# Two blocks of a gated mixer on one core: value projections in passes of 512 outputs, two slots to a pair of PSUM banks

## The chip, the cores and the metric

The kernel runs on 1 core of one Trainium2 chip. The metric is the device time of one execution in microseconds (us). The engines go by these names: PE (TensorE, matmuls), PEld (its weight loads), DVE (VectorE), ACT (ScalarE), SP (SyncE, which issues the loads).

## The reference, cut to what matters

Two different transformer blocks run one after the other on 256 tokens of 1024 channels. Each has a norm, one wide projection that is cut into parts, three mixers on these parts, gates, an output projection, and a feed-forward part. Everything is float32.

```python
def first_block(x, ...):
    h = rmsnorm(x, norm_mix_pre)
    gq, gk, gv, gg1, gr, pu, mq, mk, mv, gates = jnp.split(h @ w_in, splits, axis=-1)
    ya = gla_mixer(gq, gk, gv, gg1, gr, ...) @ w_branch_a      # gated scan, values gv
    yb = pool_mixer(pu, ...) @ w_branch_b
    yc = moba_mixer(mq, mk, mv) @ w_branch_c                   # attention, values mv
    ...
def second_block(x, ...):
    h = rmsnorm_2(x, norm1_g)
    hg_q, hg_f, hg_i, hg_g, ml_qk, ml_v, ml_if, ml_o, mb_z, mb_xbc, mb_dt, gate_pre = jnp.split(h @ w_in, split_at, axis=-1)
    o_hg = hgrn2_scan(silu(hg_q), log_f, hg_i)                 # gated scan, values hg_i
    h_ml = mlstm_scan(q_m, k_m, ml_v, i_pre, log_f_m)          # values ml_v
    ...
```

The change touches the projections `gv`, `mv` (512 outputs each), `hg_i` and `ml_v` (1024 each). They are the ones whose result is wanted with tokens on the partitions, because a scan or an attention sums over tokens with them.

## The kernel before, in words

All large weights lie in one stream in memory, cut into 170 slots of 128x2048 (1 MB). A ring of three buffers (`RING = 3`) holds them. For slot p SP loads `raw`; ACT rounds it to `whi` (`split_hi`, line 273); DVE forms the rest `wlo = raw - whi` (`split_lo`, line 280); PE multiplies. A float32 product is made of three passes of rounded operands: high by high, high by low, low by high (`three_passes`, line 285). The activations stand as `XH` and `XL` in the same way, [128, 8, 256]: channels on partitions, 8 groups of channels, 256 tokens.

A slot of the projections holds 256 output columns of all 1024 inputs. Its result fills one PSUM bank, `pp[p % 3]`, [128, 512]. There are two forms. Form B keeps the weights in the array (stationary) and streams the 256 tokens through; the outputs end on the partitions. Form A does the reverse: it keeps `XH` or `XL` of 128 tokens in the array and streams 256 weight columns; the tokens end on the partitions. Either takes 2 halves x 8 groups x 3 passes = 48 passes of 256 columns.

`PAIRS1` and `PAIRS2` list the slots of the two blocks in order: (form, kind of evacuation, place in the buffer `P`, argument). Form A stands at slots 4 and 5 (`gv`), 10 and 11 (`mv`) of block 1, and in block 2 at BLK2+8, 9, 12 and 13 (`hg_i`) and BLK2+20 to 23 (`ml_v`). ACT empties these banks with one copy of 128x512 (kind `copyA`, line 380).

Each engine has its own instruction queue, and the work of the mixers is interleaved with the slots by hand. `Stream.go` advances a queue by one slot. For PE, a turn p waits until slot p-3's bank is empty (`taken(p - RING)` counts the evacuations), then for `wlo` of slot p, and then issues the passes. For ACT and DVE, a turn p first splits the weights of slot p+2 (`ahead`), which needs slot p-1's passes to be done as the buffer is used again, and then empties the bank of slot p-1 (`evac`):

```python
self.ahead(p)
if p > self.first:
    self.evac(p - 1)
```

The gated scan (`gated_pe`, `gated_act`, `gated_dve`) runs three times (r = 0 in block 1, r = 1 and 2 in block 2). It has nine levels of scores. At a level PE waits for DVE's factors of the level before (`gated_z_ready`), issues one slot (for the levels in `LEVEL_SLOTS`), and then the scores (line 780 and its neighbours). ACT makes the exponentials of a level, copies some of the scores and takes one turn at the end of the level (`st.go`). DVE multiplies (lines 954 and 955), masks scores in (line 931) and takes its turn. In the first scan PE issues one further slot at level 0. Behind the levels PE multiplies the scores by the values (lines 788 and 789), ACT copies and squares the result (lines 867 and 869) and takes a turn, PE issues a slot meanwhile and sums the squares (line 794); a root, a reciprocal, another slot and a spread of it over partitions (line 800) end the scan.

Of the kernel before, what the change touches and what calls it, by code (L numbers as in the profile page):

```python
# [32 lines left out]
ACT = mybir.ActivationFunctionType  # L33
# [5 lines left out]
KT = D // 128  # L39
FF = 2816  # L40
FT = FF // 128
PW = 2048
EPS = 1e-6
NEG = -1e30
RING = 3
# [3 lines left out]
GQ, GK, GR, GV = 0, 2, 4, 8  # L49
MQ, MK, MV = 12, 16, 20  # L50
PU, GATE1 = 24, 28
HQ, HFG, HI, HG, HK = 0, 8, 16, 24, 48
LQ, LK, LV, LO = 32, 36, 40, 24
# [11 lines left out]
PAIRS1 = (  # L65
    [("B", "copy", GQ, 0.125)] + [("B", "copy", GK, 1.0)]
    + [("B", "copy", GR + 2 * j, 1.0) for j in range(2)]
    + [("A", "copyA", GV + j, 2) for j in range(2)]
    + [("B", "copy", MQ + 2 * j, 0.125) for j in range(2)]
    + [("B", "copy", MK + 2 * j, 1.0) for j in range(2)]  # L70
    + [("A", "copyA", MV + j, 2) for j in range(2)]
    + [("B", "copy", PU + 2 * j, 1.0) for j in range(2)]
    + [("B", "tanh", GATE1 + 2 * j, 0.5) for j in range(12)]
    + [("BR1", "mix1", j, 0) for j in range(6)]
# [5 lines left out]
LAST_O = _order.rindex("o")  # L80
PAIRS2 = (
    [("B", "copy", at + 2 * j, 1.0) for half in ((0, 1), (2, 3)) for at in (HFG, HQ) for j in half]
    + [("A", "copyA", at + j, 4) if at == HI else ("B", "copy", at + 2 * j, 1.0)
       for half in ((0, 1), (2, 3)) for at in (HI, HG) for j in half]
    + [("B", "conv", LQ + 2 * j, 2 * j) for j in range(4)]
    + [("A", "copyA", LV + j, 4) for j in range(4)]
    + [("B", "conv", XS + 2 * j, 8 + 2 * j) if what == "x" else ("B", "tanh", LO + 2 * j, 0.5) for what, j in SSD_ORDER]
    + [("B", "copy", XZ + 2 * j, 1.0) for j in range(4)]
    + [("B", "tanh", GATE2[0] + 2 * j, 0.5) for j in range(4)]
# [12 lines left out]
PAIR = dict(enumerate(PAIRS1)) | {BLK2 + n: s for n, s in enumerate(PAIRS2)}  # L102
# [11 lines left out]
def taken(p):  # L114

    who = {"copy": "act_taken", "tanh": "act_taken", "copyA": "act_taken", "none": None}.get(PAIR[p][1], "dve_taken")
    act = ("copy", "tanh", "copyA")
    return who, sum((PAIR[x][1] in act) == (who == "act_taken") for x in PAIR if x <= p and PAIR[x][1] != "none")
# [53 lines left out]
def program(nc, ctx, stream, xt, cols, consts, masks, g1w, g2w, poolw, rows_w, rows, gains, out):  # L172
# [5 lines left out]
    def S(name):  # L178
        if name not in sems:
            sems[name] = ctx.enter_context(nc.semaphore(name))  # L180
        return sems[name]
# [10 lines left out]
    Y = sb("Y", [128, 32, T], F32R)  # L192

    U = nc.alloc_sbuf_tensor_at("U", [128, 16, T], F32, offset=y_at + 16 * T * 4)
    P = sb("P", [128, POOL_TILES, T])
# [14 lines left out]
    pp = [ctx.enter_context(nc.psum_tensor(f"pp{i}", [128, 512], F32)) for i in range(RING)]  # L210
# [3 lines left out]
    hi_ready, lo_ready, pair_done = (S(n) for n in ("hi_ready", "lo_ready", "pair_done"))  # L214
# [89 lines left out]
    def pair_matmuls(pe, p, slot, form, rewrite=None):  # L304

        pe.wait_ge(lo_ready, p + 1)
        if rewrite is not None:
            first_pair(pe, slot, rewrite)
            return
        w = [t[:, slot, :] for t in (whi, wlo)]  # L310
        if form == "BR1":
            q = p - (FFN1 - 10)
            for g in range(4):
                br = (4 * q + g) % 3
                dst = (pp[slot][:, g * 256:g * 256 + 256] if g < 2
                       else bank(slot)[:, (g - 2) * 256:(g - 2) * 256 + 256])
                for k in range(4):
                    y = [Y[:, 8 * part + br * 4 + k if br < 2 else 16 + 8 * part + k, :] for part in range(2)]
                    at = (g * 4 + k) * 128
                    done = three_passes(pe, dst, [u[:, at:at + 128] for u in w], y, k == 0, k == 3)  # L320
            done.then_inc(pair_done, 1)
            return
        x = [XH, XL]
        base = 0
        if form in ("Y0", "Y1"):
            x, base = None, 16 * (form == "Y1")
        for half in range(2):
            for k in range(KT):
                dst = pp[slot][:, half * 256:half * 256 + 256]
                if form == "A":  # L330
                    lhs = [u[:, k, half * 128:half * 128 + 128] for u in x]
                    rhs = [u[:, k * 256:k * 256 + 256] for u in w]
                else:
                    at = k * 256 + half * 128
                    lhs = [u[:, at:at + 128] for u in w]
                    rhs = ([u[:, k, :] for u in x] if x else [Y[:, base + 8 * part + k, :] for part in range(2)])
                done = three_passes(pe, dst, lhs, rhs, k == 0, k == KT - 1)
        done.then_inc(pair_done, 1)

# [27 lines left out]
    def evac_act(act, p, spec):  # L367

        form, kind, at, arg = spec
        ps = pp[p % RING]  # L370
        if kind in ("copy", "tanh", "copyA", "conv"):
            act.wait_ge(pair_done, p + 1)
        if kind == "copy":
            act.activation(P[:, at:at + 2, :], ps[:, :].rearrange("p (a t) -> p a t", a=2), ACT.Copy,
                           scale=arg).then_inc(S("act_taken"), 1)
        elif kind == "tanh":
            act.activation(P[:, at:at + 2, :], ps[:, :].rearrange("p (a t) -> p a t", a=2), ACT.Tanh,
                           scale=arg).then_inc(S("act_taken"), 1)
        elif kind == "copyA":
            act.activation(P[:, at:at + arg + 1:arg, :], ps[:, :].rearrange("p (a t) -> p a t", a=2),  # L380
                           ACT.Copy).then_inc(S("act_taken"), 1)
        elif kind == "conv":
            for h in range(2):
                act.activation(P[:, at + h, :], ps[:, h * 256:h * 256 + 256], ACT.Identity,
                               bias=col("conv_b", arg + h), scale=col("conv_w", 72 + arg + h)).then_inc(conv_started, 1)
# [1494 lines left out]
def weight_stream(i):  # L1880
    s = np.empty((NPAIRS, 128, PW), np.float32)
    n = 0

    def put(a):
        nonlocal n
        s[n] = a
        n += 1

    def span(w, start, width):
        for c in range(start, start + width, 256):  # L1890
            put(pair_columns(w, slice(c, c + 256)))

    def tokens(w):
        for kh in range(2):
            for c in range(2):
                put(w[kh * 512:kh * 512 + 512, c * 512:c * 512 + 512].reshape(4, 128, 512).transpose(1, 0, 2).reshape(128, PW))

    w = i["w_in"][0]
    q, k, v, g1, r, u, mq, mk, mv, gates = np.cumsum([0, 256, 256, 512, 16, 512, 512, 512, 512, 512]).tolist()
    for start, width in ((q, 256), (k, 256), (r, 512), (v, 512), (mq, 512), (mk, 512), (mv, 512), (u, 512), (gates, 3072)):  # L1900
        span(w, start, width)
    branches = [i[f"w_branch_{x}"][0] for x in "abc"]
    for j in range(6):
        groups = [divmod(4 * j + g, 3) for g in range(4)]
        put(np.concatenate([branches[br][:, m * 128:m * 128 + 128].reshape(4, 128, 128).transpose(1, 0, 2).reshape(128, 512)
                            for m, br in groups], 1))
    tokens(i["w_out"][0])

    def ffn(gate, up, down):
        def one(g):  # L1910
            put(np.concatenate([gate[:, g * 128:g * 128 + 128].reshape(KT, 128, 128),
                                up[:, g * 128:g * 128 + 128].reshape(KT, 128, 128)], 2).transpose(1, 0, 2).reshape(128, PW))

        def two(j):
            put(down[j * 256:j * 256 + 256].reshape(2, 128, 1024).transpose(1, 0, 2).reshape(128, PW))

        one(0)
        one(1)
        for j in range(1, FT // 2):
            one(2 * j)  # L1920
            one(2 * j + 1)
            two(j - 1)
        two(FT // 2 - 1)

    ffn(i["ffn_w_gate"][0], i["ffn_w_up"][0], i["ffn_w_down"][0])
    w = i["w_in_2"][0]
    hq, hf, hi, hg, lqk, lv, lif, lo, z, xbc, dt, gates = np.cumsum(
        [0, 1024, 1024, 1024, 1024, 1024, 1024, 8, 1024, 1024, 2048, 16]).tolist()
    for start, width in (*((at + 512 * half, 512) for half in range(2) for at in (hf, hq)),
                         *((at + 512 * half, 512) for half in range(2) for at in (hi, hg)), (lqk, 1024), (lv, 1024),  # L1930
                         *(((xbc if what == "x" else lo) + 256 * j, 256) for what, j in SSD_ORDER), (z, 1024)):
        span(w, start, width)
    for b, name in enumerate(("w_br_hg_2", "w_br_ml_2", "w_br_mb_2")):
        span(w, gates + 1024 * b, 1024)
        span(i[name][0], 0, 1024)
    tokens(i["w_out_2"][0])
    up = i["w_up_2"][0]
    ffn(up[:, :FF], up[:, FF:], i["w_down_2"][0])
    assert n == NPAIRS, n
    return s  # L1940
# [49 lines left out]
```

## Time and profile before

| | |
|---|---|
| median of 3 runs | 1216.92 us (1215.71 to 1219.74) |
| the profiled execution's own time | 1219.77 us |
| its span, first to last instruction | 1218.0 us |
| PE busy | 1145.1 us, 94% |
| DVE busy | 778.6 us, 64% |
| ACT busy | 604.4 us, 50% |
| mean granted PE clock | 0.977 of full speed |
| weights loaded | 170 slots of 1 MB |

The span is the time between the first and the last instruction of one profiled execution; the time lies 1.77 us above it. Matmuls are pipelined, so that the length of one matmul in a view is longer than the time it takes of PE's queue; the latter is seen between the starts of neighbours. The granted clock is the share of full speed that PE was given; of its two levels, 1.0 is 2.4 GHz and 0.5 is 1.2 GHz.

### The profile page before, as it was taken

What the parts mean: (1) busy time and instruction counts of PE and PEld (TensorE: products, weight loads), DVE (VectorE), ACT (ScalarE), POOL (GpSimd) and SP (SyncE); (2) the same over time, 40 slices, a digit from 0 to 9 for tenths busy, and PEclk for the clock granted to TensorE, in tenths of its full rate; (3) what the DMA queues carried; (4) which work ended last, traced back from release to release, by engine and by line L of the source; (5) the groups of instructions that cost most, each with busy time, mean ns of one, the idle gap of its engine ahead of it and who ended that gap; (6) DMA issues with size and microseconds to landing.
All of it is one profiled execution on the core that took longest, in us unless ns stands there. A gap on an engine that the chain in (4) does not pass through costs nothing. (4 is left out here: it accounts for less than half of the span.)

```text
span 1218.0 us, 20514 instructions
## 1 busy us (share of the span) xinstructions
PE 1145.1 (94%) x8388; PEld 1068.7 (88%) x8388; DVE 778.6 (64%) x980; ACT 604.4 (50%) x778; POOL 0.2 (0%) x4
## 2 busy tenths in 40 slices
PE   6998999998999998989999899899998999999997
PEld 5988799987999997889898798898998798999996
DVE  6256566676555565677788544864556666777775
ACT  5454544446443435667454435545444545545553
POOL 0000000000000000000000000000000000000000
PEclk9999899999999998999999999898999999999999
DMA  8433344454555552444233133352444255555550
GB/s 303 159 105 104 138 139 156 156 184 170 181 201 172 190 189 104 146 166 139 101 127 119 70 139 138 105 173 82 162 142 168 102 181 189 195 182 175 198 178 35
DMA packets 26959, 184.69 MB, mean 152 GB/s; under 512 B 3064, under 2 KB 3592, under 8 KB 5128
## 3 DMA queue, kind: packets, MB, share of 16 engines
q1 hardware_dynamic: 26312, 181.81, 42.7%
q10 hardware_dynamic: 576, 1.85, 0.5%
q8 instruction: 55, 0.90, 0.3%
q14 instruction: 16, 0.13, 0.0%
HBM read 182.60 MB, written 1.05 MB: 151 GB/s over the span
## 5 line engine op out<-in xcount | busy, mean ns | idle before, releaser
L280 DVE TENSOR_TENSOR wlo<-raw,whi 128x2048 fp32r<-128x2048 f32 x170 | 388.9, 2291 | 236.1 <-ACT whi L273 232.1
L285 PE MATMUL pp<-XH,whi 128*128 128x256 f32 x1696 | 489.0, 288 | 13.2 <-DVE HF L955 8.0
L285 PE MATMUL pp<-XL,whi 128*128 128x256 f32 x1696 | 483.9, 285 | 0.0
L285 PE MATMUL pp<-XH,wlo 128*128 128x256 f32 x1696 | 483.8, 285 | 0.0
L273 ACT ACTIVATE whi<-raw 128x2048 fp32r<-128x2048 f32 x170 | 323.6, 1909 | 66.4 <-PE pp L285 48.5
L285 PEld LDWEIGHTS pp<-XH,whi 128*128 128x128 f32 x1696 | 329.9, 194 | 22.9 <-DVE HF L955 8.7
L285 PEld LDWEIGHTS pp<-XL,whi 128*128 128x128 f32 x1696 | 329.7, 194 | 0.8
L285 PEld LDWEIGHTS pp<-XH,wlo 128*128 128x128 f32 x1696 | 329.5, 194 | 0.0
L285 PE MATMUL pp<-Y,whi 128*128 128x256 f32 x480 | 87.0, 283 | 0.0
L1547 ACT ACTIVATE Y<-P 128x256 fp32r<-128x256 f32 x44 | 18.4, 418 | 132.7 <-DVE P L1580 132.7
L285 PEld LDWEIGHTS pp<-Y,whi 128*128 128x128 f32 x480 | 75.3, 192 | 0.0
L1493 PE MATMUL pm<-whi,Y 128*128 128x512 f32 x176 | 68.8, 391 | 0.2 <-DVE Y L1570 0.2
L1494 PE MATMUL pm<-wlo,Y 128*128 128x512 f32 x176 | 68.7, 390 | 0.0
L1495 PE MATMUL pm<-whi,Y 128*128 128x512 f32 x176 | 68.5, 389 | 0.0
L285 PE MATMUL pp<-Y,wlo 128*128 128x256 f32 x240 | 67.9, 283 | 0.0
L285 PE MATMUL pp<-whi,XH 128*128 128x256 f32 x192 | 55.3, 288 | 2.2 <-DVE HF L955 1.5
L285 PE MATMUL pp<-wlo,XH 128*128 128x256 f32 x192 | 54.3, 283 | 0.0
L285 PE MATMUL pp<-whi,XL 128*128 128x256 f32 x192 | 54.3, 283 | 0.0
L1564 DVE SCALAR_TENSOR_TENSOR P<-pp,PC,P 128x255 f32<-128x255 f32 (+1 forms) x88 | 36.4, 476 | 25.4 <-ACT P L1538 25.4
L285 PEld LDWEIGHTS pp<-Y,wlo 128*128 128x128 f32 x240 | 46.0, 192 | 0.0
L285 PEld LDWEIGHTS pp<-whi,XH 128*128 128x128 f32 x192 | 36.8, 192 | 3.5 <-DVE HF L955 1.9
L1495 PEld LDWEIGHTS pm<-whi,Y 128*128 128x128 f32 x176 | 33.0, 188 | 7.1
(302 smaller groups left out, 1360.0 us busy)
## 6 DMA issues: line engine op xcount, KB each, us to landing
raw<-stream SPq DMA_DIRECT2D x170, 1024.0 KB, 4.9
P<-gains ACTq DMA_DIRECT2D x3, 512.0 KB, 3.5
X<-xt SPq DMA_DIRECT2D x2, 512.0 KB, 4.7
out<-P SPq DMA_DIRECT2D x4, 256.0 KB, 2.3
C<-consts SPq DMA_DIRECT2D x1, 761.5 KB, 12.9
P<-rows_w ACTq DMA_DIRECT2D x1, 272.0 KB, 2.8
U<-poolw SPq DMA_DIRECT2D x1, 256.0 KB, 11.8
PC<-cols SPq DMA_DIRECT2D x1, 177.0 KB, 5.6
```

Of the source, the lines that this page charges most:

```text
L273: act.activation(whi[:, slot, :], raw[:, slot, :], ACT.Copy).then_inc(hi_ready, 1)
L280: dve.tensor_tensor(wlo[:, slot, :], raw[:, slot, :], whi[:, slot, :].bitcast(F32), ALU.subtract).then_inc(lo_ready, 1)
L285: done = pe.matmul(dst, a, b, start=first and n == 0, stop=last and n == 2, **kw)
L1493: pe.matmul(dst, Y[:, y, t], whi[:, slot, at:at + 512], start=first, stop=False, skip_group_check=True)
L1494: pe.matmul(dst, Y[:, y, t], wlo[:, slot, at:at + 512], start=False, stop=False, skip_group_check=True)
L1495: return pe.matmul(dst, Y[:, 4 + y, t], whi[:, slot, at:at + 512], start=False, stop=last, skip_group_check=True)
L1547: act.activation(Y[:, par, :], pr, ACT.Copy).then_inc(S("hidden_hi"), 1)
L1564: i = dve.scalar_tensor_tensor(c[:, lag:], src[:, 0:256 - lag], fcol("ffn_conv_w", g + (44 * k + off)), c[:, lag:], ALU.mult, ALU.add)
```

## The change

Two slots now share the work of 512 output columns. The first slot, form `W0`, holds the first 512 of the 1024 inputs, the second, `W1`, the other 512 inputs, each for the same 512 outputs. A slot keeps 128 tokens of one input group in the array and streams 512 weight columns: 2 token halves x 4 groups x 3 passes = 24 passes. Token half 0 is summed in one bank and half 1 in another: for W0 of slot p these are `pp[p % 3]` and `pp[(p + 1) % 3]`, and W1 adds into the same two. W0 therefore also waits for the evacuation of slot p-2, whose bank is its second. ACT does nothing for W0 and makes two copies of 128x512 for W1, one out of each bank. The stream holds the weights in the new order. `token_passes` (lines 360 to 365) was there before, for the output projections.

```diff
-    + [("A", "copyA", GV + j, 2) for j in range(2)]
+    + [("W0", "copyA", GV, 2), ("W1", "copyA", GV, 2)]
...
-    + [("A", "copyA", MV + j, 2) for j in range(2)]
+    + [("W0", "copyA", MV, 2), ("W1", "copyA", MV, 2)]
...
-    + [("A", "copyA", at + j, 4) if at == HI else ("B", "copy", at + 2 * j, 1.0)
+    + [(f"W{j % 2}", "copyA", at + j // 2 * 2, 4) if at == HI else ("B", "copy", at + 2 * j, 1.0)
...
-    + [("A", "copyA", LV + j, 4) for j in range(4)]
+    + [(f"W{j % 2}", "copyA", LV + j // 2 * 2, 4) for j in range(4)]
...
+        if form in ("W0", "W1"):
+            kh = int(form == "W1")
+            if kh == 0 and p - 2 in PAIR:
+
+                who, n = taken(p - 2)
+                pe.wait_ge(S(who), n)
+            for half in range(2):
+                for kq in range(4):
+                    k = 4 * kh + kq
+                    done = token_passes(pe, pp[(p - kh + half) % RING][:, :], slot, k, half, kq * 512, k == 0, k == KT - 1)
+            done.then_inc(pair_done, 1)
+            return
...
-                if form == "A":
-                    lhs = [u[:, k, half * 128:half * 128 + 128] for u in x]
-                    rhs = [u[:, k * 256:k * 256 + 256] for u in w]
-                else:
...
+        if form == "W0":
+            return
...
         elif kind == "copyA":
-            act.activation(P[:, at:at + arg + 1:arg, :], ps[:, :].rearrange("p (a t) -> p a t", a=2),
-                           ACT.Copy).then_inc(S("act_taken"), 1)
+            for half in range(2):
+                act.activation(words(at + arg * half, 0, 512), pp[(p - 1 + half) % RING][:, :], ACT.Copy).then_inc(S("act_taken"), 1)
...
+    def values(w, start, width):
+        for c in range(start, start + width, 512):
+            for kh in range(2):
+                put(w[kh * 512:kh * 512 + 512, c:c + 512].reshape(4, 128, 512).transpose(1, 0, 2).reshape(128, PW))
...
-        span(w, start, width)
+        (values if start in (v, mv) else span)(w, start, width)
...
-        span(w, start, width)
+        (values if start in (hi, hi + 512, lv) else span)(w, start, width)
```

## Rows read from the trace of the kernel before

**Rows 1.** The page's head: span, and busy time of each engine.

```profile
span 1218.0 us, 20514 instructions
...
PE 1145.1 (94%) x8388; PEld 1068.7 (88%) x8388; DVE 778.6 (64%) x980; ACT 604.4 (50%) x778; POOL 0.2 (0%) x4
```

**Rows 2.** Groups of instructions: form A's first passes, and its evacuations by time.

```profile
L285 PE MATMUL pp<-whi,XH 128*128 128x256 f32 x192 | 55.3, 288 | 2.2 <-DVE HF L955 1.5 <-DVE U L955 0.7
...
L380 ACT ACTIVATE P<-pp x12: 569/581/603, 50.6 to 692.8; 128x512 f32<-128x512 f32 x12
```

**Rows 3.** PE by stretches: length, busy, clock, DMA; 24 wide passes, then 96 narrow.

```profile
1045.31:1050.78 5.47, 5.47 (x26) 1.00 0.56 193
1050.78:1062.29 11.51, 11.51 (x97) 1.00 0.50 175
```

**Rows 4.** PE in order of time: first passes behind B9, B12 and B20.

```profile
561.67 0.39 PE L285 MATMUL pp<-XH,whi 128*128 128x256 f32 x1 [0.17 <-DVE U L955]
...
584.85 0.39 PE L285 MATMUL pp<-whi,XH 128*128 128x256 f32 x1 [0.18 <-DVE HF L955]
...
658.07 0.39 PE L285 MATMUL pp<-whi,XH 128*128 128x256 f32 x1 [0.68 <-DVE U L955]
```

**Rows 5.** ACT's copy of slot 5, and the list of PE's waits.

```profile
54.47 0.60 ACT L380 ACTIVATE P<-pp 128x512 f32<-128x512 f32 x1 [3.30 <-PE pp L285]
...
PE pm L743 <- ACT P L380: 0.7, 1, 0.7
```

**Rows 6.** PE and ACT in order of time around the start of slot 10.

```profile
87.36 0.39 PE L285 MATMUL pp<-whi,XH 128*128 128x256 f32 x1
...
87.47 0.76 ACT L849 ACTIVATE P<-pm 32x256 f32<-32x256 f32 x2 [3.65 <-PE pm L780]
...
90.20 0.60 ACT L374 ACTIVATE P<-pp 128x512 f32<-128x512 f32 x1
```

**Rows 7.** The same around the start of slot 13.

```profile
116.51 0.36 PE L285 MATMUL pp<-XH,whi 128*128 128x256 f32 x1
...
116.79 1.02 ACT L867 ACTIVATE P<-pm 128x1024 f32<-128x1024 f32 x1 [10.18 <-PE pm L789]
...
120.42 0.60 ACT L380 ACTIVATE P<-pp 128x512 f32<-128x512 f32 x1
```

**Rows 8.** The same around the start of B22.

```profile
674.84 0.36 PE L285 MATMUL pp<-whi,XH 128*128 128x256 f32 x1
...
675.12 1.03 ACT L867 ACTIVATE P<-pm 128x1024 f32<-128x1024 f32 x1 [6.79 <-PE pm L789]
...
678.74 0.60 ACT L380 ACTIVATE P<-pp 128x512 f32<-128x512 f32 x1
```

**Rows 9.** PE by stretches (length, busy, granted clock): idle times and the slots behind.

```profile
534.62:538.54 3.92, 0.00 (x1) 1.00 0.63 211
...
538.54:545.92 7.38, 7.38 (x49) 0.77 0.26 89
546.69:552.62 5.93, 5.93 (x52) 1.00 0.13 51
...
126.90:133.70 6.80, 6.80 (x24) 0.50 0.48 169
...
630.97:632.95 1.98, 0.27 (x5) 1.00 0.89 368
632.95:638.81 5.86, 5.86 (x49) 1.00 0.32 99
```

**Rows 10.** ACT and PE in order of time: later waits of the scans.

```profile
94.67 0.42 ACT L832 ACTIVATE HF<-HF 128x256 f32<-128x256 f32 x1 [0.98 <-PE pm L780]
...
103.95 0.39 PE L285 MATMUL pp<-XH,whi 128*128 128x256 f32 x1 [1.34 <-DVE HF L955]
...
126.72 0.65 PE L800 MATMUL pm<-R,C 4*128 4x256 f32 x1 [2.39 <-DVE R L980]
...
699.27 0.45 PE L1191 MATMUL pm<-P 128*128 128x256 f32 x1 [2.82 <-issue]
```

More of the change, by code:

```diff
@@ L329, in pair_matmuls @@
                 dst = pp[slot][:, half * 256:half * 256 + 256]
-                if form == "A":
-                    lhs = [u[:, k, half * 128:half * 128 + 128] for u in x]
-                    rhs = [u[:, k * 256:k * 256 + 256] for u in w]
-                else:
-                    at = k * 256 + half * 128
-                    lhs = [u[:, at:at + 128] for u in w]
-                    rhs = ([u[:, k, :] for u in x] if x else [Y[:, base + 8 * part + k, :] for part in range(2)])
+                at = k * 256 + half * 128
+                lhs = [u[:, at:at + 128] for u in w]
+                rhs = ([u[:, k, :] for u in x] if x else [Y[:, base + 8 * part + k, :] for part in range(2)])
                 done = three_passes(pe, dst, lhs, rhs, k == 0, k == KT - 1)
```

## Prediction

> **What bounds the kernel now.** I read the head of the page first: TensorE (PE) is busy for 1145.1 of 1218.0 us, 94%, ScalarE (ACT) for 50% [rows 1]. So what adds a microsecond to PE's queue, or holds it that long, is likely to show at the end; what only moves ACT or VectorE (DVE) is not, unless PE waits for it. The groups of instructions come next: the passes that the change touches are the 3 x 192 narrow ones of form A (out<-in `pp<-whi,XH` and its two partners), whose evacuations are the 12 copies of line 380 [rows 2]. The mean of a matmul in that view (288 ns) is its length in a pipeline, not what it takes of the queue. That is read from stretches between starts. 96 narrow passes take 11.51 us (120 ns each, 5.755 us a slot), 24 passes of 512 columns 5.47 us (228 ns each) [rows 3]. A slot is 48 narrow or 24 wide passes over the same weights.
>
> Last I read PE and ACT side by side in order of time at each of the 12 slots, since ACT empties the banks that PE fills: slots 4, 5, 10 and 11 of block 1, and B8, B9, B12, B13, B20 to B23 of block 2 (Bn for slot BLK2+n).
>
> **The passes.** Each of the 12 slots gets 24 wide passes for 48 narrow ones: 5.755 - 5.47 = 0.285 us less, 3.42 us for all [rows 3]. The writing of a whole `pp` bank by 512-column passes isn't in the trace; the passes of [rows 3] write a whole bank of `pm` with the same operand types, and I take their time. The Trainium skill, "TensorE: Matmul & The Clock Gate", section "Back-to-back issue gap", gives N/2.4 + 2.5 ns for a pass at the high clock: by that a slot would save only 24 x 2.5 ns = 0.06 us, and the sum below would be 2.0 us higher (nine slots count). The trace disagrees, with 228 ns for 512 columns against the page's 215.8 and 120 for 256 against 109.2, and its rows decide.
>
> Not every slot keeps its 0.285 us. Where PE waits for DVE right behind the slot, and what DVE does there doesn't hang on that slot, the saving becomes a longer wait: behind B9 (PE waits 0.17 us at 561.67), B12 (0.18 at 584.85) and B20 (0.68 at 658.07) [rows 4]. Nine slots keep it: 9 x 0.285 = 2.57 us.
>
> **The evacuations.** Two copies of 128x512 per couple of slots stay two copies, so ACT's sum is the same. But W0's copy now comes with W1's. Behind slot 5 this is felt: PE's line 743 waits for exactly this copy (54.47 + 0.60 us; PE waited 0.7 us) [rows 5], so a second one there costs between 0 (hidden by what ACT does next anyway) and its own 0.60 us; PE's wait says the latter, and I take 0.6. It cancels what slots 4 and 5 save. Behind the other W1s ACT has idle time before PE asks again, or the next point covers it.
>
> **The banks.** This is the part that costs. Slot p fills the bank that slot p-3 left. ACT empties slot p-1's bank in its turn p, behind the split of the weights of p+2. W0 takes two banks, its own and that of p-2, and waits for slot p-2's evacuation before its first pass; and W0's bank is full until W1 is done, so its copy comes in ACT's turn p+2 and not p+1. Two slacks of one turn are spent. Where does PE then arrive before ACT?
>
> *Slot 10 (W0).* In the first scan PE runs one slot more ahead of ACT than in the later ones (`gated_pe` has an extra slot at level 0 there). Slot 10 starts at 87.36. Slot 8's copy is, counting ACT's copies out of `pp` from the scan's first, the L374 row at 90.20, done at 90.80: ACT first copies level 3's scores (87.47, for which it waited on PE) and splits slot 11's weights [rows 6]. PE would stand 90.80 - 87.36 = 3.44 us. Behind it on PE stand the scores of level 4, for which ACT's exponentials and DVE's merge wait; so the whole scan slides.
>
> *Slot 13.* It needs slot 10's bank. Before, that was emptied a turn earlier; now it is the first copy of slot 11's turn, the L380 row at 120.42, behind the copy of the values (116.79), their squares and a split. PE started slot 13 at 116.51 and now can at 120.42 + 0.60 = 121.02: 4.51 us [rows 7]. Behind it stands the sum of squares (line 794), with which the rest of the scan begins.
>
> *B22 (W0, directly behind the couple B20, B21).* It needs B20's bank, which is now emptied in the turn behind B21: again behind copy (675.12), squares and split, the L380 row at 678.74, done at 679.34. PE started at 674.84 [rows 8]: 4.50 us.
>
> The others: slot 4 waits for slot 2's copy, B8, B12 and B20 for those of B6, B10 and B18. There ACT's turn comes before the exponentials that lead to PE's level, so the order itself has the copy done. B15 needs B13's first copy, behind the same copy, squares and split as slot 13, but PE has slot B14 (some 5.8 us at the price of [rows 3]) and the sums between. I take 0 for these; with that cover gone it would be one more stall of up to 4.5 us.
>
> Stalls: 3.44 + 4.51 + 4.50 = 12.45 us. The bound from below is 0 (ACT earlier), from above these lengths, since ACT's order ahead of each copy is untouched.
>
> **The clock.** The granted clock fell to half after PE had stood idle for 3.92 us (534.62): the slot behind took 7.38 us at a mean of 0.77, the next of its kind 5.93 at 1.00, so 1.45 us more. After a stretch of 1.98 us with 0.27 busy the slot took 5.86 at full clock. One drop lasted 6.80 us [rows 9]. Of the three new stalls each is longer than the gap that brought no drop, and the shortest is close to the one that did. Bounds per stall: 0 (no drop, or one that falls into the idle time) and 3.4 us (half of a 6.80 us drop). I take 1.45 each, being nearest to that row: 4.35 us.
>
> **Sum.** 12.45 + 0.6 - 2.57 = +10.48; with the clock +14.8 us. On the profiled execution's own 1219.77 us (span 1218.0 and 1.77 around it) that is 1234.6. That execution lies 2.85 us above the median of the runs, 1216.92, so on the median: **1231.7 us**, 1.2% slower.
>
> **Rivals.**
> *The passes decide and the banks don't (other side).* If ACT reached the three copies 3.44, 4.51 and 4.50 us earlier, PE would never stand, and 3.42 us less 0.6 is left, 1214.1 us (1213.5 without the second copy's price). It decides at slot 10: from where ACT is done with slot 8 by 87.36. For it: the passes do get cheaper. Against it: ahead of slot 10's copy ACT waited for PE's own scores of level 3, and then has 3.3 us of work [rows 6]; it can't be earlier. The Trainium skill, "Perfetto Trace Analysis", section "Optimizing Tensor Performance", under Matmuls, says that larger matmuls are more efficient where possible: by that the time comes out on this side, and the rows on the pass agree, those on the wait not. Chance 0.05.
>
> *The scan's later waits swallow the stalls.* PE waits 1.34 us at 103.95 and 2.39 at 126.72 [rows 10], and 2.82 at 699.27 behind B23. If these hang on something that doesn't slide, up to 6.5 us come back: 1225.2. Against it: ACT's exponentials at 94.67 waited for PE's scores, so the work behind which PE waits starts later by as much [rows 10]. Chance 0.07.
>
> *The stalls stand but the clock doesn't fall:* +10.5, 1227.4. The drops fall where PE idles, and one may lie inside a stall of 4.5 us. Chance 0.15.
>
> *The drops are long:* 3.4 us at the two longer stalls, +18.7, 1235.6. For it: before slot 13 and B22 PE had little to do for several microseconds already. Chance 0.1.
>
> **How the numbers follow.** The forecast itself (1229.5 to 1234) has 0.58, and 0.05 is left for what I don't see, mostly a further stall (B15). The range 1225 to 1237 takes in the second rival's end and no clock price on the low side, and two long drops and 1.4 us of spread on the high side; outside it are the first rival and a part of the unseen. A change under 0.3% (3.65 us) can't be told from none here: faster than 1213.3 only in part of the first rival, 0.02; between, 0.04; slower 0.94.
>
> **What the new profile would show.** Right: a PE wait of about 3.4 us for ACT before slot 10's wide passes, of about 4.5 before slot 13 and before B22, released by ACT's copies out of `pp`; wide passes of 228 ns between starts; a mean clock below 0.977; no such wait at B8, B12, B20 or B15. Wrong, if the waits aren't there (the first rival), if the later waits of DVE shrink by as much (the second), or if PE stands at other slots.

## The result, and the profile after

The changed kernel takes 1233.28 us (median of 5 runs, 1233.06 to 1237.4) against 1216.94 us before: 1.0135 of the time, 95% interval 1.0117 to 1.0153, or 16.3 us more. The forecast was 1231.7 us.

The page of the changed kernel, its head and the costliest of the new passes (line 371 is the first of the three in `token_passes`; lines lie 10 further down than before):

```profile
span 1235.6 us, 19938 instructions
...
PE 1154.3 (93%) x8100; PEld 1063.9 (86%) x8100; DVE 779.0 (63%) x980; ACT 604.5 (49%) x778; POOL 0.2 (0%) x4
...
L371 PE MATMUL pp<-whi,XH 128*128 128x512 f32 x96 | 40.5, 422 | 10.6 <-ACT P L391 4.4
```

PE issues 288 matmuls fewer, and the span is 17.6 us longer [rows 1]. ACT and DVE are as busy as before. The last row holds the answer in small: the passes had 10.6 us of idle time ahead of them, the largest part of it, 4.4 us, until ACT's copy of line 391. The list of what PE waited for (in total, times, longest) has four rows that were not there, or shorter [rows 5]:

```profile
PE pp L371 <- ACT P L391: 4.4, 1, 4.4
PE pp L285 <- ACT P L391: 4.3, 1, 4.3
PE pp L371 <- ACT P L384: 3.5, 1, 3.5
...
PE pm L753 <- ACT P L391: 1.2, 1, 1.2
```

Line 384 is ACT's plain copy, line 391 the copy of a wide couple. ACT in order of time shows which ones they are:

```profile
89.27 0.60 ACT L384 ACTIVATE P<-pp 128x512 f32<-128x512 f32 x1
...
126.52 1.09 ACT L391 ACTIVATE P<-pp 128x512 f32<-128x512 f32 x2
...
693.24 1.09 ACT L391 ACTIVATE P<-pp 128x512 f32<-128x512 f32 x2
```

They answer to the copies of [rows 6], [rows 7] and [rows 8]; the latter two are now a couple's two copies, and PE goes on behind the first. What PE did around them, by stretches (length, busy, granted clock, DMA): each stall and the slot behind it, and between them B8, which has no stall.

```profile
86.50:89.98 3.48, 0.02 (x1) 0.75 0.55 228
89.98:98.01 8.03, 8.00 (x24) 0.68 0.37 131
...
122.81:127.17 4.36, 0.05 (x2) 0.84 0.00 0
127.17:135.47 8.30, 8.30 (x48) 0.67 0.37 126
...
562.66:568.32 5.66, 5.66 (x28) 1.00 0.11 48
...
689.57:693.98 4.41, 0.01 (x1) 0.82 0.00 0
693.98:702.04 8.06, 8.06 (x24) 0.68 0.40 132
```

The reader is to see three things. PE stands 3.5, 4.3 and 4.4 us. A wide slot at full clock takes 5.66 us (B8), where the narrow one took 5.93 [rows 9], so the passes do save 0.27 us. And the slot behind each stall takes 8.0 to 8.3 us at a mean clock of 0.67 or 0.68.

### The profile page after: what moved, and what is told of

Read it like the earlier page. It is cut to its first block and busy times, and to the rows that moved or that the text cites. A ratio compares the mean times of both kernels' runs of the same rounds, so it can differ in the third digit from the quotient of the medians.

```text
span 1235.6 us, 19938 instructions
## 1 busy us (share of the span) xinstructions
PE 1154.3 (93%) x8100; PEld 1063.9 (86%) x8100; DVE 779.0 (63%) x980; ACT 604.5 (49%) x778; POOL 0.2 (0%) x4
## 5 line engine op out<-in xcount | busy, mean ns | idle before, releaser
L371 PE MATMUL pp<-whi,XH 128*128 128x512 f32 x96 | 40.5, 422 | 10.6 <-ACT P L391 4.4
L372 PE MATMUL pp<-wlo,XH 128*128 128x512 f32 x96 | 39.3, 409 | 0.0
L373 PE MATMUL pp<-whi,XL 128*128 128x512 f32 x96 | 39.2, 408 | 0.0
L1505 PEld LDWEIGHTS pm<-whi,Y 128*128 128x128 f32 x176 | 33.1, 188 | 7.0
L1503 PEld LDWEIGHTS pm<-whi,Y 128*128 128x128 f32 x176 | 33.1, 188 | 6.9 <-DVE Y L1580 0.6
```

The costliest lines, as they stand in the source:

```text
L371: pe.matmul(dst, XH[:, k, t], whi[:, slot, at:at + 512], start=first, stop=False, skip_group_check=True)
L372: pe.matmul(dst, XH[:, k, t], wlo[:, slot, at:at + 512], start=False, stop=False, skip_group_check=True)
L373: return pe.matmul(dst, XL[:, k, t], whi[:, slot, at:at + 512], start=False, stop=last, skip_group_check=True)
L1503: pe.matmul(dst, Y[:, y, t], whi[:, slot, at:at + 512], start=first, stop=False, skip_group_check=True)
L1505: return pe.matmul(dst, Y[:, 4 + y, t], whi[:, slot, at:at + 512], start=False, stop=last, skip_group_check=True)
```

## Experiments

The theory: the passes save a little, and the loss is three waits for banks that ACT empties later than PE now needs them, with the clock that falls behind each. The rivals: the wide passes cost by themselves wherever they stand; or the clock has no part in it; or the waits hang on something other than the banks.

**Slots 10 and 11 alone.** The other ten slots are put back into narrow form, here for `gv`; the others in the same way.

```diff
-    + [("W0", "copyA", GV, 2), ("W1", "copyA", GV, 2)]
+    + [("A", "copyA", GV + j, 2) for j in range(2)]
```

> Only slots 10 and 11 (mv) in wide passes, the other ten slots narrow as before. If the waits for banks are the cause: +3.44 (slot 10) + 4.51 (slot 13) - 0.57 (two slots' passes) = +7.4 us, and 1.45 us of clock for each of two stalls, so 1227 us (1225 to 1230), with ACT's waits before slot 10 and slot 13 and none at B22. If the wide passes themselves cost the 16.3 us, spread over their 12 slots, two slots give +2.7: 1219.7 us.

Measured: 1230.25 us, 1.0104 (1.0087 to 1.0121). PE's list of waits:

```profile
PE pp L286 <- ACT P L399: 4.3, 1, 4.3
PE pp L376 <- ACT P L389: 3.5, 1, 3.5
```

Two slots bring two stalls and some 12.6 us of the 16.3. The places are as the theory says, the size is just above the range of 1225 to 1230: 3.5 + 4.3 - 0.57 = 7.2 us of waits less passes leave 5.4 for the clock, not 2.9. The trace has three places for it and not two: slot 10 took 8.19 us and slot 13 8.39, and the values' product ahead of slot 13 (lines 788 and 789 in the kernel before) took 4.09 from its first start to its last, where it took 2.50 before.

**B22 and B23 alone.**

> Only B22 and B23 (the second half of ml_v) wide, the other ten narrow. B22's second bank is then B20's, which a narrow slot's copy empties one turn earlier, so by the theory of the banks the wait is for B20's copy in ACT's turn at B21, long done: no stall, -0.57 us, 1216.4 us (1215 to 1219). If the stall at B22 comes of B22 itself being wide, +4.5 - 0.57 + 1.45 = 1222.3 us. If the passes cost by themselves: 1219.7 us.

Measured: 1215.90 us, 0.9987 (0.9973 to 1.0001). PE waits for no copy before B22. A wide slot there costs nothing of itself.

**B20 to B23.**

> B20 to B23 (all of ml_v) wide, the other eight narrow: the counterpart of the run with B22 and B23 alone. If B22 stalls because it stands directly behind another wide couple, the 4.5 us are back: 4.5 - 0.86 + 1.5 to 2.1 of clock = +5.1 to 5.7, 1222 to 1223 us, and PE waits 4.4 us for ACT's copy before B22. If not, 1216 us as there.

Measured: 1219.90 us, 1.0024 (1.0011 to 1.0037). PE by stretches: the stall before B22, B22, then B24 and B25.

```profile
674.27:678.68 4.41, 0.01 (x2) 1.00 0.00 0
678.68:685.91 7.23, 7.23 (x24) 0.76 0.44 145
...
695.34:702.76 7.42, 7.42 (x49) 0.77 0.18 76
705.25:711.05 5.80, 5.80 (x50) 1.00 0.54 182
```

The stall is back in full, so it belongs to a wide couple directly behind another, and the passes are cleared. The time is 2 to 3 us below what was expected, and two parts of this can be seen. The stall is as long as in the changed kernel, but the clock fell only behind it (1.00 in the stall, 0.76 in B22): B22 took 1.57 us more than the 5.66 of a wide slot at full clock, where it took 2.40 more in the changed kernel. And in the kernel before, B25 (from 700.36 us) ran at a mean clock of 0.77 and took 7.31 us, with B24 at full clock and a wait of 2.82 us between them [rows 10]:

```profile
700.36:707.67 7.31, 7.31 (x51) 0.77 0.56 171
```

Here the half clock lies in B24, the wait behind it shrinks to 1.33 us, and B25 takes 5.80: 1.5 us come back. The changed kernel has the same there (B24 7.42 us, the wait 1.35). With both, 4.4 + 1.57 - 0.86 - 1.5 gives 3.6 us, inside the interval (1.3 to 4.5).

**The eight slots without a stall.** Slots 4, 5, B8, B9, B12, B13, B20 and B21 wide.

> Slots 4, 5, B8, B9, B12, B13, B20 and B21 wide, slots 10, 11, B22 and B23 narrow: the eight slots for which no stall was seen. Theory of the banks: slots 4 and 5 cancel against the second copy behind slot 5, three more slots keep 0.285 us, so -0.9 us: 1216.1 us (1215 to 1219). B22 and B23 follow a wide couple; B23 may just wait for the copy of the couple's first half. If the passes cost by themselves, 8/12 of 16.3: 1227.8 us.

Measured: 1214.49 us, 0.9976 (0.9966 to 0.9986). Eight of the twelve slots cost nothing; they gain 2.9 us, where the account of slots gave 0.9. The remaining 2 us aren't explained by any wait that I could find. They aren't shown to come from the slots, either: single executions differ by as much where no slot changed. From the first matmul of line 1317 (1335 here) to the end each kernel issues the same 2672 matmuls, and this took 396.05 us in the kernel before, 391.45 here, and 393.83 in the narrow kernel with ACT's turn put ahead (further down):

```profile
821.95:1218.00 396.05, 377.97 (x2672) 0.98 0.44 153
818.85:1210.30 391.45, 374.97 (x2672) 0.99 0.45 155
821.57:1215.40 393.83, 377.91 (x2672) 0.97 0.44 154
```

**PE kept busy while it stalls.** The changed kernel, with passes whose result nobody reads ahead of the three waits:

```diff
+FILL = {10: 14, 13: 18, BLK2 + 22: 18}
...
+                    if p in FILL:
+                        self.eng.wait_ge(lo_ready, p + 1)
+                        for n in range(FILL[p]):
+                            self.eng.matmul(bank(4), XH[:, n % KT, 0:128], whi[:, p % RING, (n % 4) * 512:(n % 4) * 512 + 512],
+                                            start=True, stop=True, skip_group_check=True)
                     if p - RING in PAIR:
```

> The changed kernel with extra 512-column passes on PE (14 before slot 10, 18 before slot 13, 18 before B22) into a bank that nobody reads, issued in the time in which PE otherwise stands idle for a bank: 3.2, 4.1 and 4.1 us of them. The output is not touched. If a part of the loss is the clock that falls behind the idle time: the stalls stay (12.45 us) and the half clock behind them goes, 1226 to 1230 us, mean clock back to about 0.977. If the clock has no part in it: 1233 us.

Measured: 1226.88 us, 1.0083 (1.0066 to 1.0100). PE by stretches, the filled stalls and the slots behind them:

```profile
85.78:89.17 3.39, 3.29 (x14) 1.00 0.51 215
89.17:94.82 5.65, 5.65 (x24) 1.00 0.50 178
117.90:122.34 4.44, 4.25 (x20) 1.00 0.00 0
122.34:128.26 5.92, 5.92 (x48) 1.00 0.51 165
677.60:682.18 4.58, 4.30 (x21) 1.00 0.00 0
682.18:687.80 5.62, 5.62 (x24) 1.00 0.49 159
```

The stalls last as long as before, and the slots behind them take 5.65, 5.92 and 5.62 us at full clock instead of 8.03, 8.30 and 8.06. So the clock is a price of its own: 1.0135 - 1.0083 = 0.0052 of the time, 6.3 us, which the useless passes win back; the two intervals together leave 3 us either way. The product ahead of slot 13 is at full clock here too, 2.50 us. (The two traces lie 15.0 us apart, as one is of the slowest execution of its kernel and the other of the fastest; the medians decide.)

**The wait between the halves.** Only the second half of W0 writes into the second bank, so the wait can stand there.

```diff
-            if kh == 0 and p - 2 in PAIR:
-
-                who, n = taken(p - 2)
-                pe.wait_ge(S(who), n)
             for half in range(2):
+                if kh == 0 and half == 1:
+                    who, n = taken(p - 2)
+                    pe.wait_ge(S(who), n)
```

> The changed kernel with W0's wait for its second bank put between its two halves: 12 passes (2.74 us) go into the first bank before it. Theory of the banks: the stall at slot 10 shrinks from 3.44 to 0.70 us and the one at B22 from 4.5 to 1.8, slot 13's 4.5 stays (its only bank is full); -5.5 us and the clock behind the first and the last, about 2 us each: some 9.5 us below the changed kernel, 1224 us (1222 to 1227). If PE waited for something else at the start of W0, nothing changes: 1233 us.

Measured: 1224.00 us, 1.0051 (1.0034 to 1.0068). The waits, in PE's list:

```profile
PE pp L285 <- ACT P L390: 4.3, 1, 4.3
...
PE pp L370 <- ACT P L390: 1.6, 1, 1.6
...
PE pp L370 <- ACT P L383: 0.5, 1, 0.5
```

3.5 became 0.5, 4.4 became 1.6, and the one at slot 13 stayed, as the theory has it.

**ACT's turn put ahead.** In the scan, ACT takes the turn that empties the couple's banks before it waits for the values' product, and not behind the squares.

```diff
+        st.go(1)
         act.wait_ge(S("gated_o_ready"), r + 1)
         ...
            .then_inc(S("gated_squares"), 1)
-        st.go(1)
         load_sqrt(act)
```

> The changed kernel with ACT's turn behind the scan's levels put ahead of its wait for the values' product (before the copy and the squares) in all three scans. Theory of the banks: slot 13 and B22 find their banks empty, 9.0 us of stall and the clock behind it (about 2 us each) go, slot 10's stall stays: about 13 us below the changed kernel, 1220.5 us (1218 to 1223). If the stalls at slot 13 and B22 hang on the split of the next weights or on DVE, 1233 us.

Measured: 1220.18 us, 1.0026 (1.0015 to 1.0037). Of the waits for copies out of `pp` by wide or following slots one is left:

```profile
PE pp L371 <- ACT P L384: 3.5, 1, 3.5
```

**The same move in the kernel before.**

> A control: the kernel before, all slots narrow, with ACT's turn put ahead as in the two others. If the move by itself is neutral, what it gives the changed kernel is the stalls: 1217 us (0.998 to 1.002). If it shortens the scan by itself, by up to the split and copy that ACT then no longer has between the squares and the root (2.5 us per scan), the gain of the others isn't the banks' alone: down to 1210 us.

Measured: 1217.25 us, 1.0000 (0.9989 to 1.0012). The move is neutral by itself, so what it gives the changed kernel, 13 us, is the two stalls and their clock.

**Both edits.**

> Both edits, all twelve slots wide. Theory of the banks: 0.7 us of stall is left at slot 10; nine slots keep 0.285 us (-2.57), the second copy behind slot 5 costs 0.6: -1.3 us against the kernel before, 1215.6 to 1216.6 us (0.999). If wide slots cost something besides the three stalls, it stands here by itself: over 1219 us.

Measured: 1213.21 us, 0.9969 (0.9956 to 0.9982), faster than both kernels. The waits that remain:

```profile
PE pm L752 <- ACT P L390: 1.2, 1, 1.2
...
PE pp L370 <- ACT P L383: 0.5, 1, 0.5
```

With all twelve slots wide and the stalls gone the change gains 3.8 us. The account of slots gives 1.3; as with the eight slots, some 2.5 us more were gained than it has. The half-clock stretches of these two profiles lie elsewhere than in the one of before, which may be the cause, but no run separates it.

## Why the prediction was right, step by step

**The passes.** 0.285 us a slot was forecast; B8 shows 0.27 (5.93 to 5.66 us), B12 0.26 (5.83 to 5.57). The rows of passes into `pm` held for `pp`.

**Savings that are lost behind B9, B12 and B20.** The three waits of [rows 4] grew by what the passes saved, as forecast, from 0.17, 0.18 and 0.68 us to:

```profile
577.37 0.39 PE L285 MATMUL pp<-XH,whi 128*128 128x256 f32 x1 [0.46 <-DVE U L965]
...
600.57 0.50 PE L371 MATMUL pp<-whi,XH 128*128 128x512 f32 x1 [0.44 <-DVE HF L965]
...
672.87 0.50 PE L371 MATMUL pp<-whi,XH 128*128 128x512 f32 x1 [0.93 <-DVE U L965]
```

So the account of nine slots held here. The 2 us and more that the eight slots and the run of both edits gained beyond it lie elsewhere, and their cause stays open.

**The second copy behind slot 5.** PE's wait went from 0.7 to 1.2 us: 0.5 against the 0.6 taken.

**The banks.** 3.44, 4.51 and 4.50 us were forecast; 3.50, 4.31 and 4.41 were measured, at these three places and no others. These are counted from the end of PE's last matmul; between the starts of PE's instructions, as in the forecast, they are 3.6, 4.6 and 4.6. That it is the banks is shown from both sides: the stalls go when the bank is asked for later or emptied sooner, and B22's comes and goes with the couple ahead of it.

**The clock.** This is the term that was mis-sized. 1.45 us per stall were taken from the row of one idle time (4.35 us in all); the three slots behind the stalls took 2.34, 2.37 and 2.40 us more than their like at full clock (8.00 against 5.66, 8.30 against 5.93, 8.06 against 5.66). The rows of the stalls, with clocks of 0.75, 0.84 and 0.82, say that the drop began while PE stood, and the slot's mean of 0.67 or 0.68 that most of the slot ran at half clock; in the row that I had taken only a part did (0.77). Reckoned from these clocks, half clock lasted 6.8 to 6.9 us at each stall, like the drop of 6.80 us in [rows 9], and 1.4 to 1.7 us of it fell into the idle time; in the row taken it lasted 3.4. The stall's length doesn't settle this: behind the same stall at B22 the run of B20 to B23 lost 1.57 us. The forecast also had no term for the values' product ahead of slot 13, which ran mostly at half clock (the kernel before, then the changed one):

```profile
113.87:116.37 2.50, 2.50 (x14) 1.00 0.00 0
...
118.30:122.47 4.17, 4.17 (x14) 0.59 0.01 4
```

That is 1.67 us more; such a loss (1.4 to 1.7 us) stands in the traces of the three kernels with the full stall at slot 10 and in no other; what brings them wasn't tested apart. 1.5 us came back at B25. In this one execution that makes 2.34 + 2.37 + 2.40 + 1.67 - 1.5 = 7.3 us; the run with PE kept busy puts the whole at 6.3, give or take 3: 12.2 to 12.8 of stalls + 0.5 - 2.57 + 6.3 = 16.4 to 17.0, against 16.3 measured. That it comes so close is in part luck: with what the run of both edits gained (3.8 us, with a stall of 0.5 left) in place of the account of slots it would be 14.2 to 14.8. So it is in part luck, too, that the forecast came within 1.6 us with a clock term some 2 us too small. The bound of 3.4 us held for each slot behind a stall.

**The rivals.** The passes don't decide while the banks stand in the way; with both edits they do, and then the time comes out on that side (0.9969). There the Trainium skill, "Perfetto Trace Analysis", section "Optimizing Tensor Performance", agrees with the runs: it calls larger matmuls more efficient where possible. The scan's later waits swallowed nothing: PE still waited 1.34 and 2.39 us where it did [rows 10]. What the wait behind B23 gave back was clock, not stall. That the clock wouldn't fall was wrong. The drops were long, at all three stalls, but part of each fell into the idle time: long drops at the two longer stalls (8.25 us in all) lay as far above the 6.3 us as the forecast's own 4.35 lay below.

## What to carry to other kernels

A ring of buffers has a slack, counted in turns of the engine that empties it; a slot that takes two buffers, or holds one until the next slot is done, spends it. Before such a change, look up in the trace for each place when the emptying instruction ends and when the next writer would start: the difference is the stall, to 0.2 us here. Ask for the second buffer where it is first written, and let the emptying engine take its turn before a long wait and not behind it. And when the engine that stalls is TensorE, price the stall at its length and, from the cases here, another third to two thirds of it (1.6 to 2.4 us for 3.5 to 4.4).

## What the runs showed of the hardware that was not expected

In the changed kernel a stall of 3.5 to 4.4 us cost another 2.3 to 2.4 us in the slot directly behind it, more than the 1.45 us after an idle time of 3.92 us in the kernel before; the stall of 4.4 us in the run of B20 to B23 cost 1.57. Passes that nobody needs, issued into a free bank during the stalls, kept the granted clock there and in the slots behind at 1.00 and saved 6.3 us of time (3 either way). And a drop that falls ahead of a wait can be free: in B24 it took 1.5 us from the wait behind it.
